# Multiplying the identity with itself where TensorE waits, at 15 places of a kernel of two transformer blocks

### What does this kernel compute?

```python
def half_ffn_sublayer(x, mod, j, wi, wo, g, b):
    y = 0.5 * swiglu(modulate(x, mod, j), wi, wo)      # modulate: x * (1 + scale) + shift
    return post_norm_update(x, y, mod, j, g, b)        # layer_norm(ALPHA * x + gate * y)

def second_block(x, c, ctx, c_ctx, ...):
    for i in range(2):
        ...
        x = half_ffn_sublayer(x, mod_lat, 0, ffn_wi[i, 0], ffn_wo[i, 0], g[0], b[0])
        h = modulate(x, mod_lat, 1)
        y = window_sink_attention(h, ...) if i == 0 else fourier_mix(h, fourier_wo[0])
        x = post_norm_update(x, y, mod_lat, 1, g[1], b[1])
        x = half_ffn_sublayer(x, mod_lat, 2, ffn_wi[i, 1], ffn_wo[i, 1], g[2], b[2])
    return x
```

### What does the change do?

A stage `Spin` is put in front of 15 stages. It takes the PSUM bank that was handed out last (among those not held), waits on PE until this bank's last use is emptied, and then multiplies the 128x128 fp32 identity with itself n times into it. Nothing reads the result.

```diff
+    def spare_bank(self):
+        i = self.ring_at - 1
+        while self.ring[i % len(self.ring)] in self.held:
+            i -= 1
+        return self.take_bank(self.ring[i % len(self.ring)])
...
+class Spin(Stage):
+    def plan(self, s):
+        self.use = self.k.spare_bank()
+        yield
+
+    def pe(self, s):
+        s.wait_ge(("ld", "ident"), self.k.empty(self.use))
+        for _ in range(self.n):
+            last = s.e.matmul(self.k.ps(self.use[0])[:, 0:P], self.m["ident"][:], self.m["ident"][:], start=True, stop=True)
+        s.then_inc(last, "pe_spin", ("bank", *self.use))
+        yield
...
+        self.spins = {name: Spin(k, "spin_" + name, n) for name, n in (
+            ("begin", 20), ("br1", 20), ("x0", 32), ("x_ffn0", 8), ("q", 12), ("turn_k", 32), ("win", 12), ("x2", 18),
+            ("x_ffn2", 8), ("x3", 15), ("x_ffn3", 8), ("x4", 15), ("fourier", 20), ("x5", 18), ("x_ffn5", 8))}
...
-        go(self.begin, self.mem_t, self.v_mem, self.turn_rows, self.x_t)
+        go(self.begin, self.mem_t, spin["begin"], self.v_mem, self.turn_rows, self.x_t)
...
-        go(self.gain2, self.x0)
+        go(self.gain2, spin["x0"], self.x0, spin["x_ffn0"])
...
-        go(self.turn_k, self.split_v, self.win, self.rows_01)
+        go(spin["turn_k"], self.turn_k, self.split_v, spin["win"], self.win, self.rows_01)
...
-        go(self.fold_3, self.x3, self.gain_3)
+        go(self.fold_3, spin["x3"], self.x3, self.gain_3, spin["x_ffn3"])
```

More of the change, by code:

```diff
@@ L306, in load_weights, with __init__ @@
                 s.dma(view(self.raw(n)), src, f"raw{place}", ("raw", n))
+class Spin(Stage):
+    def __init__(self, k, name, n):
+        super().__init__(k, name)
+        self.n = n
+    def plan(self, s):
[7 more added lines that the diff above has]
+        yield
 class Lhs(Stage):
@@ L2926, in steps @@
             return {"plan": stage.plan, "pe": stage.pe, "act": stage.act, "dve": stage.dve, "pool": stage.pool}[kind](s)
+        spin = self.spins
         def go(*stages):
@@ L2992, in run @@
             pass
-        go(self.yt1, self.br1)
+        go(self.yt1, spin["br1"], self.br1)
         warm(ACT.Sqrt)
@@ L3047, in run @@
         paced(self.x_ffn0, chain(self.mod0d), self.mod0d.steps(), ending=[self.fold_ctx, self.ctx1])
-        go(self.sinks, self.kv_ctx, self.fold_x1, self.xa, self.gain_a, self.q, self.double_ctx, self.turn_ctx,
+        go(self.sinks, self.kv_ctx, self.fold_x1, self.xa, self.gain_a, spin["q"], self.q, self.double_ctx, self.turn_ctx,
            self.split_kc, self.split_vc, *self.rotate_q, self.kv, *self.rotate_k, self.double, self.q_t)
         warm(ACT.Exp)
-        go(self.turn_k, self.split_v, self.win, self.rows_01)
+        go(spin["turn_k"], self.turn_k, self.split_v, spin["win"], self.win, self.rows_01)
         warm(ACT.Sqrt)
-        go(self.mix0, self.fold_f2, self.x2, self.gain_2)
+        go(self.mix0, self.fold_f2, spin["x2"], self.x2, self.gain_2, spin["x_ffn2"])
         warm(ACT.Silu)
@@ L3062, in run @@
         paced(self.x_ffn3, chain(self.mod1b), self.mod1b.steps())
-        go(self.fold_4, self.x4, self.gain_4, self.fourier, self.rows_11)
+        go(self.fold_4, spin["x4"], self.x4, self.gain_4, spin["fourier"], self.fourier, self.rows_11)
         warm(ACT.Sqrt)
-        go(self.mix1, self.fold_5, self.x5, self.gain_5)
+        go(self.mix1, self.fold_5, spin["x5"], self.x5, self.gain_5, spin["x_ffn5"])
         warm(ACT.Silu)
```

### What did one profiled run look like?

One profiled execution on the slowest core, in us unless ns is written; L12 is line 12 of the kernel. 1 busy time (PEld: TensorE's weight loads), 2 busy tenths in 40 slices (PEclk: granted clock), 3 DMA queues, 4 the chain that ended last, 5 costly groups with the idle time before them and its releaser, 6 DMA issues.

```text
span 2165.5 us, 24701 instructions
## 1 busy us (share of the span) xinstructions
PE 2001.6 (92%) x9742; PEld 1661.2 (77%) x9742; DVE 1550.4 (72%) x1906; ACT 1001.1 (46%) x1164; POOL 199.1 (9%) x264
## 2 busy tenths in 40 slices
PE   6999999889999899999989998688999899888996
PEld 5989778678877778788768886467887788777885
DVE  4667774778666788779867778877877887766544
ACT  4444564354345566644344344564343443344342
POOL 1000000000000000001011100451110111000000
PEclk9999999999999899999989999799999999989999
DMA  7656454446554898777568854116886698434550
GB/s 284 215 170 237 151 181 175 163 154 231 197 175 156 336 349 305 271 272 255 173 213 277 285 190 143 40 54 216 309 287 223 220 317 288 176 117 160 190 193 21
DMA packets 252051, 453.03 MB, mean 209 GB/s; under 512 B 11872, under 2 KB 141152, under 8 KB 251936
## 3 DMA queue, kind: packets, MB, share of 16 engines
q1 hardware_dynamic: 224848, 359.17, 47.6%
q0 software_dynamic: 26400, 90.12, 11.9%
q10 hardware_dynamic: 688, 2.16, 0.3%
HBM read 450.35 MB, written 1.05 MB: 208 GB/s over the span
## 4 chain that ended last, share of the span: by engine, by line
PE 81%; DVE 11%; ACT 4%; issue 2%; DMA 1%; POOL 1%; ACTq 0%; DVEq 0%; SPq 0%
PE bank L2158 32%; PE bank L2185 15%; PE bank L481 13%; PE bank L547 5%; PE bank L1788 4%; PE bank L1811 3%; DVE lo L269 3%; ACT hi L260 1%; PE bank L2169 1%; PE bank L2039 1%; POOL work L952 1%; PE bank L345 1%; DVE bn L1195 1%; PE bank L1680 1%; DVE work L1291 1%
## 5 line engine op out<-in xcount | busy, mean ns | idle before, releaser
L269 DVE TENSOR_TENSOR lo<-raw,hi 128x2048 fp32r<-128x2048 f32 x330 | 752.0, 2286 | 280.7 <-ACT hi L260 279.1
L260 ACT ACTIVATE hi<-raw 128x2048 fp32r<-128x2048 f32 x330 | 628.2, 1910 | 308.0 <-PE bank L2185 171.0
L2158 PE MATMUL bank<-hi,xt_hi 128*128 128x512 f32 x1008 | 403.9, 401 | 9.7 <-DVE xt_lo L404 9.7
L2158 PE MATMUL bank<-hi,xt_lo 128*128 128x512 f32 x1008 | 396.9, 394 | 0.0
L2158 PE MATMUL bank<-lo,xt_hi 128*128 128x512 f32 x1008 | 396.0, 393 | 0.0
L2158 PEld LDWEIGHTS bank<-hi,xt_hi 128*128 128x128 f32 x1008 | 191.8, 190 | 49.6 <-issue 11.4
L2158 PEld LDWEIGHTS bank<-hi,xt_lo 128*128 128x128 f32 x1008 | 191.3, 190 | 41.6
L2158 PEld LDWEIGHTS bank<-lo,xt_hi 128*128 128x128 f32 x1008 | 192.1, 191 | 38.8 <-issue 0.2
L2185 PE MATMUL bank<-hi,ht_hi 128*128 128x512 f32 x504 | 165.7, 402 | 6.0 <-DVE ht_lo L2250 6.0
L2185 PE MATMUL bank<-hi,ht_lo 128*128 128x512 f32 x504 | 161.6, 394 | 0.0
L2185 PE MATMUL bank<-lo,ht_hi 128*128 128x512 f32 x504 | 161.4, 394 | 0.0
(11 more groups left out here) (389 smaller groups left out, 3261.1 us busy)
## 6 DMA issues: line engine op xcount, KB each, us to landing
raw<-in_ffn_wi SPq DMA_DIRECT2D x220, 512.0 KB, 4.9
raw<-in_w SPq DMA_DIRECT2D x68, 1024.0 KB, 6.6
raw<-in_ffn_wo SPq DMA_DIRECT2D x55, 1024.0 KB, 5.0
raw<-in_w_in SPq DMA_DIRECT2D x40, 1024.0 KB, 5.1
spare<-in_mod_w POOLq DMA_DIRECT2D x76, 512.0 KB, 6.2
b<-in_mod_w POOLq DMA_DIRECT2D x68, 512.0 KB, 5.3
raw<-in_w SPq DMA_DIRECT2D x32, 512.0 KB, 4.5
raw<-in_w_branch SPq DMA_DIRECT2D x12, 1024.0 KB, 5.0
```

The lines of the kernel that those rows point to most:

```text
L260: s.then_inc(s.e.activation(self.m["hi"][:, n % SPLIT_SLOTS, 0:used], self.raw(n)[:, 0:used], ACT.Copy), "act_hi", ("hi", n))
L269: s.then_inc(s.e.tensor_tensor(self.m["lo"][:, n % SPLIT_SLOTS, 0:used], self.raw(n)[:, 0:used], self.m["hi"][:, n % SPLIT_SLOTS, 0:used]. ...
L2158: last = s.e.matmul(ps[:], a[:, kk, tok], b[:, j, :], start=(kk == 0 and p == 0), stop=(kk == KD - 1 and p == 2))
```

### How fast was the old version?

| | us |
|---|---|
| time, median of 3 (lowest, highest) | 2167.94 (2165.45, 2170.93) |
| the profiled execution: its own time | 2167.28 |
| its span in the trace | 2165.5 |
| PE busy | 2001.6 (92%) |
| DVE busy | 1550.4 (72%) |
| ACT busy | 1001.1 (46%) |
| granted TensorE clock, mean | 0.962 |

### Faster or slower?

New time over old: 1.0196, so slower.

The kernel with the 15 stages takes 2208.73 us (median of 4, 2207.73 to 2215.21) against 2167.17 us of the kernel before in the same runs: 1.0196 times as long, 95% interval 1.0172 to 1.022. It is 41.6 us slower.

What follows compares the result with a forecast made beforehand. PE was taken to bound the kernel, its clock falling where it waits for VectorE and ScalarE between sublayers. Feed-forward boundaries (-1.5 to +1.5 us each), long gaps (-2 to -6 together) and the rest summed to about -4: 2164 us, range 2150 to 2178.

Steps and rivals of the forecast that it cites:

- The late start: Feed-forward boundary: spins wait for the last residual evacuation (1682.78) and tile 3's bank, so can't begin when PE falls idle.
- the slack before the second transposes (1.05 us) and the quicker transposes hide most of it: Before the norm's transposes: 15 products take 2.0 to 3.7 us, run past 1683.50, but the overrun is mostly hidden.
- 1 to 2 us late, which costs about what a full clock returns: Before the feed-forward: eight products start at about 1691, take 1 to 2 us; delay and clock gain about cancel.
- The sum: Four feed-forward boundaries -1.5 to +1.5 us each, long gaps -2 to -6 together, rest near zero: about -4 us.
- 0.13 us at full clock, 0.25 at half: Time of one identity product in a spin, taken at the transposes' pace; 15 take 2.0 to 3.7 us.
- the long gaps (32 products) should gain 1 to 3 us each: Long gaps filled with 32 products: each gains 1 to 3 us, together -2 to -6 us.
- The rest near zero: Places other than the four feed-forward boundaries and the long gaps: change of about zero.
- The way to the other side: Late spins never hold the clock and only delay, by 1.5 us at nine places, giving 2180 us.
- The ceiling: Clock held: a boundary returns about 1 us of transposes, 1.6 of matmuls; four feed-forwards and some four other places, 15 to 20 us.

### Why was the prediction wrong?

The forecast was 2164 us, within 2150 to 2178 us, with 0.36 for faster and 0.26 for slower. The kernel took 2208.73 us, and the main cause is this: each spin takes the PSUM bank that was handed out last, waits until VectorE or ScalarE has emptied it, and by then PE's next real work is about ready, so the products run in front of it instead of in the gap. With the same 246 products in a bank that is emptied early the kernel took 2158.80 and 2154.64 us, 50 and 54 us less; with the late bank and one product per spin it took 2176.65 us. So 9 us are the waits, and 32 us are what is left of 83 us of products, most of them begun too late.

**The late start was seen, and rightly.** At the boundary between two feed-forwards the forecast read from the trace before that the spin before the norm's transposes waits for the last residual evacuation and the one before a feed-forward for the last transposed tile. The trace after shows both: 2.81 us of wait, then products; 3.63 us of wait, then products.

**The step that failed first was the price behind it: "the slack before the second transposes (1.05 us) and the quicker transposes hide most of it", and "1 to 2 us late, which costs about what a full clock returns".** At that boundary the two spins took 5.1 and 2.8 us. Against the start of the matmuls ahead, the transposes began 4.4 us later; slack and quicker transposes hid 2.75 us of that; the feed-forward's spin, with its wait, added 4.0 us; the clock gave 1.0 us back, and 4.6 us stayed. The sum had -1.5 to +1.5 us for each of four feed-forward boundaries; they cost 3.7 to 5.4 us where the norm and the feed-forward stand together, and 4.2 us at the first.

**The larger part of the miss was the size of one product.** It was taken from transposes of a 128x128 fp32 tile, "0.13 us at full clock, 0.25 at half". A product of the identity with itself is two recorded instructions with a weight load each. With the early bank 64 of these records took 7.0 us at a granted clock of 1.00, which is 0.22 us per product. With the late bank the first 25 of 64 took 5.5 us at 0.50, which is 0.44 us per product. So it was about 1.7 times as dear as assumed. The Trainium skill's page FP8 and Floating Point Precision, section TensorE Precision Notes, says that true fp32 takes four passes through the array; the trace agrees, if a rounded-operand matmul is taken as one pass: those of 512 columns start 0.227 us apart, 0.057 us per 128 columns, and 0.22 us is 3.9 times that. With transposes in place of the products, that is with the size assumed, the kernel took 2181.02 us: 28 us of the miss are the size, and 17 us are there without it.

**The other part was "the long gaps (32 products) should gain 1 to 3 us each".** No row was read for which bank such a spin would wait on. Before the keys' transposes it waits 10.76 us instead of 8.37, for a low half that VectorE computes after the copies the transposes need, and then multiplies for 9.9 us: 12.3 us, the largest item of the change. Left in alone, it made the kernel 9.2 us slower. The other long gap, before the transposes of the second block's first feed-forward, did not gain either: 0.7 us stayed behind its transposes. The forecast took one boundary for all, and the worst place was of another kind.

**"The rest near zero" was put down without a row, and was not zero.** The products before the third branch's product cost nearly all of 7.9 us (a wait of 6.24 us for the bank, then 7.3 us of products, where PE had waited 5.17 us), and the norm and the Fourier mixer together 3.9 us.

**The way to the other side was named and drawn too small.** "The late spins never hold the clock and only delay, by 1.5 us at nine places" gave 2180 us. The delays were 2.5 to 3.6 times that where norm and feed-forward stand together, about 8 us at the third branch and 12.3 us before the keys' transposes. The other half of that sentence did not hold: the clock was held in part (0.966 on the mean against 0.962, with more work done) and paid. Of PE's 2057.6 us of busy time 83.2 are products, so its real work took 27.2 us less than the 2001.6 of before. But PE's idle time fell only from 163.9 to 149.7 us, so 83.2 - 27.2 - 14.2 = 41.8 us of the profiled span stayed.

**The ceiling was about right for PE's work and too high for the kernel's time.** "Were the clock held, 15 to 20 us" would come back. With products that start at once, at a mean clock of 0.977 and 0.978, PE was busy 18.3 and 21.7 us less with its real work (2044.1 and 2039.9 us less 60.8 and 60.0 of products, against 2001.6; the ends of matmuls are modelled), but the kernel was only 8.7 and 12.0 us faster by the medians, and 4.3 and 7.4 us in the very executions of these busy times. Part of what PE gains turns into waits for VectorE: behind the boundary between two feed-forwards the first down product, which had not waited before, waited 0.72 us in one run and 2.07 us in its repeat. The clock was not held everywhere either: at that boundary it still fell to 0.5 between the two groups of products. With one product in the early bank nothing came back (2167.28 us), so the gain comes from the work that fills the gap. The Trainium skill's page TensorE: Matmul & The Clock Gate, section The HAM clock gate, says that the throttled state is the default and that activity releases it; the trace agrees: before the keys' transposes the granted clock was 0.50 for the last 8.0 us of the spin's wait and the first 5.5 us of its products, and 1.00 for the rest and the transposes behind.

### What carries over to other kernels?

Filler work costs nothing only while it both starts and ends within the wait; read which semaphore opens it. A resource "last handed out" is the one that is emptied last, so a filler that borrows it begins when the real work does; the one that will be handed out next is free at once, and that choice was worth 50 us here. Price a filler by the same form of instruction in a trace: a full fp32 product is not a transpose of the same shape. And look at every place by itself: at one of the two longest gaps that were to be filled, the bank came free only after the work that the gap waited for. Last, PE time that a fuller clock gives back is kernel time only where no other engine is next to be waited for: here it was about half at most.

### What did the runs show of the hardware?

- A 128x128 by 128x128 fp32 product is recorded as two matmuls and two weight loads, and takes 0.22 us at full clock; a transpose of the same tile leaves one record, and eight take 1.04 us.
- PE at half clock recovered on these throwaway products alone: before the keys' transposes, with the late bank, the granted clock was 0.50 in 1380 to 1384 us, 0.95 in 1384 to 1386, 1.00 after.
- It recovered on transposes of the identity alone too: with one transpose in place of each product, at the same place, PE stood idle for 10.75 us, the clock was 0.50 for the first 3.6 us of transposes (1363.9 to 1367.5 us) and 1.00 for the rest.
- Holding the clock in most of the gaps is worth 8.7 to 12 us of 2167 here (0.4 to 0.6%), though the mean granted clock rose by 0.015 to 0.016. Summed over the trace, the clock was at half for about 165 us before, in 104 of which PE was busy, and for about 100 us with the first run of early products, in 80 of which it was busy: some 40 of the 65 us won were time in which PE had stood idle.
